# Fewer weight transfers under way, and some TensorE work reordered and widened, in a hybrid attention, mLSTM and ConvGLU layer

### What is the reference?

```python
h = rms_norm(x, norm_mix_g)
proj = h @ w_in                     # 1024 -> q,k,v (attention), q,k,v,o (mLSTM), i,f, two gates
A = ...                              # MoBA block-sparse causal attention, rotary q/k: 8 heads of 64
M = ...                             # mLSTM, 4 heads of 128, causal conv of width 4 + SiLU on q,k
merged = sigmoid(g_a) * (A @ w_branch_attn) + sigmoid(g_m) * (M @ w_branch_mlstm)
x = x + merged @ w_out
h2 = rms_norm(x, norm_ffn_g)
u = causal_dwconv(h2 @ w_up, conv_ffn)      # 1024 -> 2 * 2816, width 3
gate, up = split(u)
x = x + (silu(gate) * up) @ w_down          # 2816 -> 1024
return rms_norm(x, norm_final_g)
```

### What was edited?

A load `n` is now issued only when load `n - 2` has landed, so that at most two are under way. The second `GM` gate projection goes from behind `kv` step 16 to behind step 15, and in steps 15 and 16 VectorE gates an mLSTM key tile before it convolves the next one. `BM` 0 goes from between `kv` 30 and 31 to behind the probability transposes 4 and 5. The held `DN` products (and the residual product `RES`) are held from the second half of each `UP` tile on instead of the first. The 128-wide form is used for the last 58 instructions of 256 in `UP` tiles 2 to 10 and for the last 80 elsewhere, instead of the last 40.

```diff
-BEGUN, REFILL, COVER, ROOM = 14, 195, 40, 20
+IN_FLIGHT = 2
+BEGUN, REFILL, ROOM = 14, 195, 20
+COVER, COVER_BARE = 58, 80
...
-          14: [("QM",)], 16: [("GM", 1, 0), ("GM", 1, 1)], 17: [("gcol",), ("decay",), ("expm",)], 18: [("cos",), ("sin",)],
+          14: [("QM",)], 15: [("GM", 1, 0), ("GM", 1, 1)], 17: [("gcol",), ("decay",), ("expm",)], 18: [("cos",), ("sin",)],
...
-          29: [("score", 4), ("score", 5), ("probT", 2), ("probT", 3)], 30: [("BM", 0)],
-          31: [("score", 6), ("score", 7), ("probT", 4), ("probT", 5)]}
+          29: [("score", 4), ("score", 5), ("probT", 2), ("probT", 3)], 31: [("score", 6), ("score", 7), ("probT", 4), ("probT", 5), ("BM", 0)]}
...
-HELD = {('UP', 0, 0): ('RES',), ('UP', 2, 0): ('DN', 0), ('UP', 3, 0): ('DN', 1), ... ('UP', 9, 0): ('DN', 7)}
+HELD = {('UP', 0, 1): ('RES',), ('UP', 2, 1): ('DN', 0), ('UP', 3, 1): ('DN', 1), ... ('UP', 9, 1): ('DN', 7)}
...
@@ sync: load(n)
+                if n > IN_FLIGHT:
+                    ahead = n - IN_FLIGHT
+                    sp.wait_ge(w_loaded[slot_of[ahead]], loads_into(ahead))
                 sp.dma_start(raw(n), w[n]).then_inc(w_loaded[slot_of[n]], 16)
...
@@ vector: kv step i
+            def gate_k(n):
+                dve.wait_ge(km_tanh, n + 1)
+                dve.scalar_tensor_tensor(kmT[:, n, :], B(("KM", n)), 1.0, cacc[:, n % 2, :], ALU.add, ALU.mult).then_inc(
+                    km_ready, 1)
+                dve.wait_ge(km_ready, n + 1)
+                dve.nop().then_inc(freesem(("KM", n)), 1)
...
+                    if 15 <= i < 17:
+                        gate_k(i - 13)
                     if m >= 0 and KV[u] == "KM":
...
-                    if 13 <= i < 17:
-                        (the same gate, behind the convolution)
+                    if 13 <= i < 15:
+                        gate_k(i - 13)
...
@@ tensor: stand
+                cover = COVER if load[0] == "UP" and load[1] > 1 else COVER_BARE
...
-                        tile = W_TILE if alone or held or pe.left() > COVER else P
+                        tile = W_TILE if alone or held or pe.left() > cover else P
```

More of the change, by code:

```diff
@@ L99 @@
     ORDER += [("kv", _i)] + between(_i)
-HELD = {('UP', 0, 0): ('RES',), ('UP', 2, 0): ('DN', 0), ('UP', 3, 0): ('DN', 1), ('UP', 4, 0): ('DN', 2), ('UP', 5, 0): ('DN', 3), ('UP', 6, 0): ('DN', 4), ('UP', 7, 0): ('DN', 5), ('UP', 8, 0): ('DN', 6), ('UP', 9, 0): ('DN', 7)}
+HELD = {('UP', 0, 1): ('RES',), ('UP', 2, 1): ('DN', 0), ('UP', 3, 1): ('DN', 1), ('UP', 4, 1): ('DN', 2), ('UP', 5, 1): ('DN', 3), ('UP', 6, 1): ('DN', 4), ('UP', 7, 1): ('DN', 5), ('UP', 8, 1): ('DN', 6), ('UP', 9, 1): ('DN', 7)}
 ORDER += [("probT", 6), ("probT", 7)] + [("pv", _h) for _h in range(AH)] + [("BM", 1), ("atT",), ("BA", 0), ("BA", 1), ("OUT", 0, 0),
```

### What did one profiled run look like?

One profiled execution on the slowest core, in us unless ns is written; L12 is line 12 of the kernel. 1 busy time (PEld: TensorE's weight loads), 2 busy tenths in 40 slices (PEclk: granted clock), 3 DMA queues, 4 the chain that ended last, 5 costly groups with the idle time before them and its releaser, 6 DMA issues.

```text
span 290.5 us, 8629 instructions; the slowest of 8 cores (284.8 to 290.5 us)
## 1 busy us (share of the span) xinstructions
PE 257.6 (89%) x3553; PEld 210.0 (72%) x3553; DVE 133.3 (46%) x328; ACT 91.2 (31%) x200; POOL 4.2 (1%) x16
## 2 busy tenths in 40 slices
PE   5799999999993799999999877869988999899981
PEld 4676888788882688897877676858956677678930
DVE  0657462789887416846863211202253233323442
ACT  2676126450113527463334230001421111111141
POOL 1021100000000000000000000000000000000000
PEclk9797799999997799999999979997999999999998
DMA  6999924495599130349479999999999999997001
GB/s 103 298 359 323 335 89 146 171 349 209 194 292 321 64 105 42 108 157 299 168 256 298 271 345 325 342 335 343 337 332 343 324 336 336 320 323 253 2 0 38
DMA packets 11387, 69.66 MB, mean 240 GB/s; under 512 B 1295, under 2 KB 1551, under 8 KB 3413
## 3 DMA queue, kind: packets, MB, share of 16 engines
q1 hardware_dynamic: 11125, 68.83, 71.8%
q10 hardware_dynamic: 224, 0.28, 0.3%
HBM read 68.84 MB, written 0.26 MB: 238 GB/s over the span
## 4 chain that ended last, share of the span: by engine, by line
PE 65%; DVE 14%; issue 9%; ACT 8%; DMA 2%; DVEq 1%; ACTq 0%; SPq 0%
PE ps L250 64%; DVE cacc L1013 2%; DMA w_slot<-w 2%; ACT w_hi L632 1%; ACT dec L754 1%; DVE cv L1191 1%; PE ps L254 1%; DVE cacc L1011 1%; DVE ps L1008 1%; DVE qcv L1082 1%; ACT cv L796 1%; ACT ps L703 1%; DVE w_lo L834 0%; DVE kmT L1022 0%; DVE rows L935 0%
## 5 line engine op out<-in xcount | busy, mean ns | idle before, releaser
L250 PEld LDWEIGHTS ps<-h,w_slot 128*64 128x64 f32 (+1 forms) x1302 | 51.0, 141 | 5.6 <-issue 4.3
L250 PE MATMUL ps<-h,w_slot 128*64 128x66 f32 (+1 forms) x1302 | 53.2, 227 | 0.0
L250 PE MATMUL ps<-w_slot,glu 128*64 128x512 f32 x88 | 25.6, 605 | 5.0 <-issue 3.2
L250 PE MATMUL ps<-w_hi,hT_hi 128*128 128x512 f32 x64 | 26.3, 444 | 3.2 <-ACT w_hi L643 3.2
L250 PEld LDWEIGHTS ps<-h_own,w_slot 128*64 128x64 f32 x896 | 26.9, 137 | 2.5 <-issue 2.5
L250 PE MATMUL ps<-h_own,w_slot 128*64 128x66 f32 (+1 forms) x896 | 27.8, 222 | 0.0
L250 PE MATMUL ps<-hT_hi,w_hi 128*128 128x512 f32 x64 | 27.1, 423 | 0.0
L250 PE MATMUL ps<-hT_hi,w_lo 128*128 128x512 f32 x64 | 25.7, 402 | 0.0
L250 PE MATMUL ps<-hT_lo,w_hi 128*128 128x512 f32 x64 | 25.7, 401 | 0.0
L1191 DVE SCALAR_TENSOR_TENSOR cv<-ps,par,cv 128x64 f32<-128x64 f32 x88 | 18.9, 277 | 14.0 <-ACT cv L796 12.9
L250 PE MATMUL ps<-w_lo,hT_hi 128*128 128x512 f32 x64 | 25.3, 427 | 0.0
(11 more groups left out here) (216 smaller groups left out, 305.1 us busy)
## 6 DMA issues: line engine op xcount, KB each, us to landing
w_slot<-w SPq DMA_DIRECT2D x62, 1024.0 KB, 16.8
x_win<-xT SPq DMA_DIRECT2D x8, 256.0 KB, 8.2
w_slot<-w SPq DMA_DIRECT2D x4, 256.0 KB, 7.4
gF<-g_final SPq DMA_DIRECT2D x2, 128.0 KB, 17.0
par<-params ACTq DMA_DIRECT2D x1, 145.5 KB, 4.0
mask_f<-key_mask SPq DMA_DIRECT2D x1, 132.0 KB
wif<-w_if SPq DMA_DIRECT2D x1, 128.0 KB, 8.4
out<-out_sb SPq DMA_DIRECT2D x1, 128.0 KB, 2.4
```

The costliest lines, as they stand in the source:

```text
L250: return self.eng.matmul(out, lhsT, rhs, start=start, stop=stop)
```

### What were the times without the change?

| | |
|---|---|
| time, two runs | 292.54 and 298.32 us, median 295.43 |
| profiled execution | 292.05 us, span of its slowest core 290.5 us (cores 284.8 to 290.5) |
| TensorE (PE) busy | 257.6 us, 89% |
| VectorE (DVE), ScalarE (ACT) busy | 133.3 us, 91.2 us |
| DMA share, rate, 160 to 185 us | 0.99, 320 GB/s |
| DMA share, rate, 210 to 240 us | 1.00, 334 GB/s |
| DMA share, rate, 240 to 270 us | 0.88, 294 GB/s |
| instruction fetch queue q8 | 29 packets, 0.48 MB |
| chain that ended last | PE 65%, DVE 14%, issue 9%, ACT 8%, DMA 2% |
| weight loads, issue to landing, loads issued 144.8 to 239.6 us | 6.1 / 22.6 / 29.6 us (min, median, max) |

### What did the forecast say?

The prediction took TensorE to bound the kernel nearly everywhere, except around 90 to 101 us (VectorE and ScalarE). Its terms, +1.2 - 2.5 - 0.2 + 1 - 3 = -3.5 us from 292.5 to 295.4, gave about 290.5 us, range 285.5 to 296.5.

### What happened to the run time?

The kernel now needs 2.3% more time.

The changed kernel took 299.39 us (median of 11 runs) against 293.21 us for the kernel before (10 runs). The ratio is 1.023 with a 95% interval of 1.018 to 1.028: 6 to 7 us slower. In some executions the cores of one die show a lower clock and take longer, and the ratios and intervals here leave those out while the medians include them. The profiled execution had spans of 285.5 to 297.9 us by core (before 284.8 to 290.5).

A forecast was written before the change was run, and what follows sets the result against it.

The forecast's parts named there:

- shortens the instruction fetches: With two loads under way instead of about seven, fetches wait less and most of the remaining 3.2 us of stalls go.
- weight supply has slack: Weight loads: the last lands some 15 us before its use, so a slightly lower rate does no harm.
- The gate order itself: Around 90 to 101 us: the 4.97 us bank wait goes, but TensorE waits elsewhere; 1.2 us lost in the sum.
- the term for the clock: After the earlier gating, TensorE's longer idle time may lower its clock: up to 1 us more lost.
- The branch tile among the last heads: Some 2.1 us of branch work fills TensorE's 3.1 us wait for probabilities, and the last scores start earlier: 2.5 us gained.
- a cover of 58 would only move the wide steps: Later up tiles: count fixed at about five widened steps a tile, so they move rather than multiply; 1 us paid.
- 5.5 us paid: Branch, output and first up tiles: ten more widened steps at some four fetches, against about 5.7 us of stalls covered.
- 2 us gained later by shorter fetches: Stalls for issue left after the covers, 3.2 us: most go with two loads under way, 2 us gained.
- 1 us of clock: Beside the 2 us from shorter fetches, perhaps 1 us gained by the clock.
- The named way to the other side: Fetches no shorter, widened steps cost 5.5 us plus 0.6 in nine later tiles, stream gaps: about 302 us; over 2% slower 0.14.

### Why was the prediction wrong?

The forecast was 290.5 us, 3.5 us faster, with a range of 285.5 to 296.5; the changed kernel took 299.39 us, 2.3% more than the kernel before.

**The main cause: a load that the reordering pushed back, which the forecast did not see.** It treated the move of the second mLSTM gate ahead of `kv` step 16 as a matter of PSUM banks and of the order on the engines. The order of the loads follows the order of the work, so the gate's 2 MB moved ahead of the first attention key weights. TensorE needs them at step 16, but ScalarE splits them at step 11, and all of its and VectorE's later work stands behind that split. ScalarE's wait for them grew from between 1.6 and 3.2 us to between 8.2 and 10.7 us on the cores, and the next mark on the chain, the tanh of the mLSTM query, came at 90.1 us in the mean of the cores instead of 85.2. With this one load moved in the kernel before, all else left, it was issued 5 us later, as its slot came free later, and took 9.9 us instead of about 6 to land behind the gate's two, and the ratio was 1.021 (1.013 to 1.029); with it put back in the changed kernel the ratio fell from 1.023 to 0.995 (0.991 to 1.000). The error is an omitted term of 5 to 8 us. The diff shows nothing of it: the line that builds the load list is unchanged.

**The limit of two loads under way.** The change issues a load only when the load two before it has landed. The forecast said that this shortens the instruction fetches and that "weight supply has slack", the last load landing some 15 us before its use. The first half held: alone in the kernel before, the limit cut TensorE's waits for issue from 6.9 to 3.3 us (mean of the cores; these are stalls at about one in every 256 instructions) and gave a ratio of 0.988 (0.981 to 0.995). The second half failed by size. The forecast took the rate to be "slightly lower"; from 200 to 230 us it fell from 335 to 302 GB/s, and the last load was issued at 279 us instead of about 238. The slack was real at 335 GB/s and gone at 302. The chain of waits of the changed kernel shows each load released by the landing of an earlier one, link after link:

```profile
224.76 7.88 DMA w_slot<-w
...
232.70 6.56 DMA w_slot<-w
...
239.32 6.28 DMA w_slot<-w
...
245.66 5.94 DMA w_slot<-w
...
251.67 8.89 DMA w_slot<-w
```

Two MB in each such link of 6 to 9 us is all that can come. The load rate in 40 slices from 230 to 260 us has holes:

```profile
GB/s 317 448 404 208 87 55 98 273 371 339 273 306 404 459 371 153 393 382 361 164 262 360 492 219 273 360 415 284 164 153 328 317 295 295 371 415 350 77 33 87
```

With four loads under way the rate was 341 GB/s, TensorE never waited for a load, and the ratio was 1.000 (0.993 to 1.007). That the holes are the time between a landing and the first data of the load released by it fits this, but no run shows it by itself.

The Trainium skill, "DMA: Bandwidth & Descriptors", section "Anatomy of one DMA — SWDGE (gpsimd) path", gives for the path issued from GpSimd a fixed cost of about 2.0 us beside the bytes, most of it the receipt of the last write; an estimate by its formula is 4.4 us for 1 MB. The loads here are issued by SyncE; the quickest between 40 and 75 us landed in 4.7 us on the slowest core and in 4.7 to 6.0 us on all, near that estimate. That such a fixed cost is what two loads fail to bridge is an inference.

**The two losses act together.** With two loads under way, the end hangs on when the stream begins. A head that is 5 us late starts the stream late too, and TensorE cannot make it up, because it runs into the missing weights from 249 us on. These waits cost more than their length: from 260 to 280 us the granted clock was 0.77 instead of 1.00, and the eight matmuls of the down product behind the wait of 4.53 us took 3.65 us, where those of the one before it took 1.94:

```profile
261.16 3.65 PE L251 MATMUL ps<-w_slot,glu 128*64 128x512 f32 x8
```

With the load put back and the limit kept, the last issue and the mean span both came 5.3 us earlier, although TensorE's waits for loads stayed about the same (7.5 and 8.4 us in the mean). With the load late, lifting the limit took the ratio from 1.023 to 1.004 (0.998 to 1.010). With the load in place it made no measurable difference (0.995 to 0.989, intervals overlapping). So the limit cost about 2% only where the stream also started late. The limit by itself in the kernel before (0.988) is at least as fast as the whole change with the load put back (0.995, 0.991 to 1.000): with this limit, no gain of the other parts shows.

**The gate order itself.** The forecast put the earlier second gate, with VectorE's gating moved ahead of a convolution, at 0.7 us lost, and up to 1 more by the clock; its sum had 1.2. From the tanh of the mLSTM query to the first mLSTM scores the profile shows 24.0 us instead of 20.9, 3.0 us lost. The late load is not in this: with the load put back the stretch takes 23.1 to 24.6 us by core, and with only the load moved 20.9. The mechanism is the one named, and the term for the clock was too small. The sine transposes came 15.9 us after the tanh instead of 14.9, 1.0 us lost to the order, and from there to the scores it took 8.0 us instead of 6.0, 2 us lost to the clock. The waits of 4.83 and 3.20 us stand ahead of the cosine and sine transposes. The granted clock from 100 to 120 us was 0.74 instead of 1.00; the three-part products behind the sine transposes took up to 0.63 us each instead of 0.39. In the chains the same 24 matmuls cost, before and then after:

```profile
101.74 5.52 PE ps L250 x24
```

```profile
108.79 7.12 PE ps L251 x24
```

That is 1.6 us of the 2. The clock had fallen to the lower of its two levels, 1.2 GHz, after a stretch in which TensorE was mostly idle (3.4 of the 10 us from 100 to 110 us busy, granted clock 0.59). By the Trainium skill, "TensorE: Matmul & The Clock Gate", section "Part 1: The HAM clock gate", the array runs at 1.2 GHz after idling; the trace agrees.

**The branch tile among the last heads.** The forecast was 2.5 us gained by putting the first branch projection into the wait for the last probabilities. That wait fell from 3.1 to 0.9 us on every core, and the stretch from the mLSTM scores to the value products by 2.2 us, so the step held. It left out a second gain of about the same size: the value products behind the wait took 5.2 to 6.7 us by core before (mean 6.0) and 4.0 to 4.1 after. The granted clock in them was 0.73 on the slowest core before and 1.00 on the slowest core after. All five other kernels here with the branch projection in the wait show 4.0 to 4.1 us, and the three with the order of before 5.3 to 6.8.

**The covers.** A cover is the number of instructions at the end of each 256 for which the 128-wide form is used. The forecast counted that a cover of 58 would only move the wide steps of the later up tiles, and the number of 128-wide instructions in all up tiles went from 106 to 118, so that held. It set 5.5 us paid, 40 more wide steps at 0.137 us, against 5.7 us saved in the branch, output and first up tiles. Over branch, output and up tiles together 40 more steps were wide (234 instead of 154 instructions from 160 us on). It set 2 us gained later by shorter fetches, and 1 us of clock. The stretch from the value products to the sixth down product gained 7.8 us, and about 10 at equal work. Its issue waits fell from 7.4 to 0.6 us in the two profiles, and the granted clock from 160 to 200 us was 0.98 in the mean of the cores instead of 0.89, so more was gained there than was forecast. The covers and the limit together left 0.5 us of issue waits in the whole kernel (mean of the cores). Either alone leaves 3.3 (limit alone) or 4.3 us (covers, no limit). Going back to the old covers and held products without the limit raised the waits to 7.5 us and the ratio from 1.004 to 1.017, with overlapping intervals, so a gain of about 1% is likely but not shown.

**The named way to the other side** was that fetches stay long, the widened steps cost, and two transfers leave gaps, for about 302 us. Its figure lies nearer to the measured time than the forecast does, but not by its mechanism: the fetches became shorter, and of its three steps only the gaps made a net loss. The reordering of the loads was in no branch of the forecast.

### What carries over to other kernels?

Where a prefetch list is derived from the work list, write down the new position of each load before you move an item, and compare it with the first engine that touches the data, here the one that splits the weights, not the matmul that uses them. A limit on transfers under way is worth its shorter instruction fetches only as long as the slack holds, computed at the lower rate and from the time at which the stream really starts; here four loads of 1 MB kept the full rate and two did not. A wait removed from one engine is worth nothing when the next wait hangs on the same chain, and longer idle time of TensorE comes back as a lower clock.

### What did the runs show of the hardware that was not expected?

- Two loads of 1 MB under way on each of 8 cores gave 282 to 313 GB/s a core from 200 to 230 us; four gave 340 to 344, and as many as the slots allow 332 to 344.
- A wait of TensorE costs more than its length: the same 64 value products took 5.2 to 6.7 us behind a wait of 3.1 us in two pieces, at a granted clock of 0.73 on the slowest core, and 4.0 to 4.1 us where the wait was 0.9 us, at 1.00.
- TensorE's waits for issue depend on how many loads are under way: 6.9 us in the mean of the cores without a limit and 3.3 us with two loads, with the same instructions on TensorE. With four loads and the wide covers they were 3.8 to 7.1 us, no less than with no limit (1.6 to 6.4 us). So the relief came at the depth at which the stream has gaps; that the fetches pass through these gaps is an inference and was not tested by itself.
